# Six weight slots instead of five for the expert steps, and staging in blocks half as large

### Which function is being tuned?

```python
gprob = softmax(x @ rg_w + rg_b); gp, gidx = top_k(gprob, 1)     # 1 of 4 groups
sel = (x @ re_w + re_b) of that group
ew, eidx = top_k(softmax(sel), 2); ew = ew / ew.sum(-1)          # 2 of its 8 experts
hid = silu(einsum("nd,edf->nef", x, w_gate)) * einsum("nd,edf->nef", x, w_up)
out = einsum("nef,efd->nd", hid * gate[:, :, None], w_down)      # d = 1024, f = 256
h = layer_norm(ALPHA * h + out)
```

### What does the change do?

The ring gets a sixth slot, which lies partly in the room of the arena behind it; both are now one tensor. The staging buffers hold one contraction block (128x512 for each of three tiles) instead of two, there are four of them instead of three, and a step has 12 chunks instead of 6. Gate and up are each loaded by one transfer of 1 MB instead of two of 512 KB, and wait for the end of the gate and up products of the former expert, not for half of them. Experts are announced three loads late instead of two. The early loads are six, in an order of their own for each layer.

```diff
     SLOT = 3 * C * F
-    SLOTS = 5
+    SLOTS = 6
     EARLY = SLOTS
-    SHARED, H_SLOT = SLOTS - 2, SLOTS - 1
+    SHARED, H_SLOT, ARENA_SLOT = SLOTS - 3, SLOTS - 2, SLOTS - 1
...
-        UNIT = 2 * 2 * F
...
-        NCH = C // 2
+        UNIT = 2 * F
...
         CHUNK = (PER - 1) * UNIT
-        STAGED = 3
...
-        CHUNKS = NCH + FK
...
+        STAGED = 4
...
+        CHUNKS = C + 2 * FK
...
-        LAG = 2
+        MIX_LAG, LAG = 2, 3
+        assert LAG <= SLOTS - PER + 1
+        EARLY_ORDER = [(0, 1, 2, SHARED, ARENA_SLOT, H_SLOT), (0, ARENA_SLOT, 1, 2, SHARED, H_SLOT)]
...
-                for half in range(2):
-                    if upto is not None:
-                        wait_gate_up_used(layer, upto, half)
-                    at = half * KC * F
-                    for first, src in ((0, gate), (u, up)):
-                        sp.dma_start(s[:, first + at:first + at + KC * F], src[:, at:at + KC * F], **cond
-                                     ).then_inc(slot_loaded[r % SLOTS], 16)
+                if upto is not None:
+                    wait_gate_up_used(layer, upto)
+                sp.dma_start(s[:, 0:u], gate, **cond).then_inc(slot_loaded[r % SLOTS], 16)
+                sp.dma_start(s[:, u:2 * u], up, **cond).then_inc(slot_loaded[r % SLOTS], 16)
                 if upto is not None:
                     wait_down_used(layer, upto)
                 sp.dma_start(s[:, 2 * u:3 * u], down, **cond).then_inc(slot_loaded[r % SLOTS], 16)
...
+                elif place(n) == ARENA_SLOT:
+                    if layer == 0:
+                        sp.wait_ge(proj_done, 2 * NT)
+                    else:
+                        sp.wait_ge(b_mixed, C * len(NORM_PIECES))
+                    sp.wait_ge(state_out, 16 * (3 + 2 * layer))
...
+                for rank in EARLY_ORDER[layer]:
+                    n = SEQ_EXP[layer] + rank
+                    wait_free(layer, n)
+                    load_expert(layer, rank)
...
-                    for c in range(NCH):
-                        pe.wait_ge(dve_staged[l], CHUNKS * s + (c + 1))
-                        pe.wait_ge(act_staged[l], CHUNKS * s + (c + 1))
-                        for i in range(2):
-                            k = 2 * c + i
-                            for x in range(PER):
...
+                    for k in range(C):
+                        pe.wait_ge(dve_staged[l], CHUNKS * s + (k + 1))
+                        pe.wait_ge(act_staged[l], CHUNKS * s + (k + 1))
+                        for x in range(PER):
+                            own = slice(x * RT, (x + 1) * RT)
+                            w = gate_up_piece(rank, k) if x == 0 else buffer_of(k)[:, x - 1, :]
+                            ins = nc.tensor.matmul(ps[own, B_GU, :], xT_e[:, k, own], w, start=(k == 0), stop=(k == C - 1))
                         ins.then_inc(chunk_used[l], 1)
...
+                    for k in range(C):
+                        if not first or k >= STAGED:
+                            wait_buffer(s, k)
+                        for x in (1, 2):
+                            if k == 0:
+                                dve.wait_ge(weights_ready, ranks[x - 1] + (SEQ_EXP[l] + 1))
+                            ins = nc.vector.tensor_copy(as_gate_up(buffer_of(k)[:, x - 1, :]), gate_up_piece(ranks[x - 1], k))
+                        ins.then_inc(dve_staged[l], 1)
+                        if k == STAGED - 1 and not first:
+                            copy_y(before, second)
```

More of the change, by code:

```diff
@@ L89, in build_decoder_step @@
         ring_base = (nc.sbuf_base + 31) // 32 * 32
-        ring = sb("ring", [P, SHARED * SLOT + C * T + DIAGS * P + C * SB + NT * D + D])
+        RING = SHARED * SLOT + C * T + DIAGS * P + C * SB + NT * D + D
+        KC = C // 2
+        WORK = 4640
+        ARENA = 2 * C * T + 4 * KC * P + WORK
+        room = sb("room", [P, RING + ARENA])
+        ring, arena, slots = room[:, 0:RING], room[:, RING:RING + ARENA], room[:, 0:SLOTS * SLOT]
+        base = ring_base + 4 * RING
         assert C * T + DIAGS * P + C * SB >= SLOT
@@ L103, in build_decoder_step @@
         assert H_SLOT * SLOT + SLOT <= at + D
[L106 to L110, removed]
+        assert ARENA_SLOT * SLOT <= RING
         def rounded(name, shape, at):
@@ L226, in build_decoder_step @@
         FK = F // P
-        UNIT = 2 * 2 * F
-        assert FK * D == 2 * UNIT and C == 8 and FK == 2
-        NCH = C // 2
+        UNIT = 2 * F
+        assert DH == UNIT and C == 8 and FK == 2
         CHUNK = (PER - 1) * UNIT
-        STAGED = 3
-        staged = arena[:, 0:STAGED * CHUNK].rearrange("p (b x n) -> p b x n", b=STAGED, x=PER - 1)
-        CHUNKS = NCH + FK
-        BUFFER_OF = (2, 0, 1)
-        assert CHUNKS % STAGED == 0 and BUFFER_OF[(NCH - 1) % STAGED] == STAGED - 1
+        STAGED = 4
+        at = SLOTS * SLOT - RING
+        staged = arena[:, at:at + STAGED * CHUNK].rearrange("p (b x n) -> p b x n", b=STAGED, x=PER - 1)
+        at += STAGED * CHUNK
+        CHUNKS = C + 2 * FK
+        assert CHUNKS % STAGED == 0
         def buffer_of(c):
-            return staged[:, BUFFER_OF[c % STAGED]]
-        AHEAD = 5
-        at = STAGED * CHUNK
+            return staged[:, c % STAGED]
+        AHEAD = CHUNKS - C + 1
         x_rows, xT_e, y_rows = [arena[:, at + i * D:at + (i + 1) * D] for i in range(3)]
+        x_at_arena = at
         at += 3 * D
@@ L251, in build_decoder_step @@
         tail = ring[:, SHARED * SLOT:SHARED * SLOT + 6 * D]
-        picked = [tail[:, 2 * D * b:2 * D * (b + 1)] for b in range(3)] + [work[:, 2 * D * b:2 * D * (b + 1)] for b in range(2)]
-        at = (STAGED - 1) * CHUNK
-        assert at >= C * T
+        picked = [tail[:, 2 * D * b:2 * D * (b + 1)] for b in range(3)] + [arena[:, C * T + 2 * D * b:C * T + 2 * D * (b + 1)] for b in range(2)]
+        at = x_at_arena
+        assert at >= C * T + 4 * D
         gate_y = [[arena[:, at + (2 * t + c) * P:at + (1 + 2 * t + c) * P] for c in range(2)] for t in range(NT)]
-        assert at + 2 * NT * P <= ARENA - WORK
+        assert at + 2 * NT * P <= x_at_arena + 2 * D
         def z_bank(t):
@@ L417, in raw_chunk, with gate_up_piece, down_piece, as_gate_up @@
             return w[:, c * KC:(c + 1) * KC, p.col:p.col + P]
-        LAG = 2
+        MIX_LAG, LAG = 2, 3
+        assert LAG <= SLOTS - PER + 1
+        EARLY_ORDER = [(0, 1, 2, SHARED, ARENA_SLOT, H_SLOT), (0, ARENA_SLOT, 1, 2, SHARED, H_SLOT)]
         def slot(n):
[L422 to L435, removed]
+            return slots[:, place(n) * SLOT:(place(n) + 1) * SLOT]
+        slots_gu = slots.rearrange("p (s u k f) -> p s u k f", s=SLOTS, u=3, k=C)
+        slots_dn = slots.rearrange("p (s u k n) -> p s u k n", s=SLOTS, u=3, k=FK)
+        def gate_up_piece(rank, k):
+            return slots_gu[:, bass.ds(rank % SLOTS, 1), 0:2, k, :]
+        def down_piece(rank, k, half):
+            return slots_dn[:, bass.ds(rank % SLOTS, 1), 2, k, half * DH:(half + 1) * DH].rearrange("p s n -> p (s n)")
+        def as_gate_up(ap):
+            return ap.rearrange("p (o u f) -> p o u f", o=1, u=2)
+        DOWNS = [(C + 2 * k + half, k, half) for k in range(FK) for half in range(2)]
         def record(engine, s, first, n):
@@ L508, in load_expert @@
             def load_expert(layer, r, which=None, upto=None):
-                s = ring[:, r % SLOTS * SLOT:(r % SLOTS + 1) * SLOT]
+                s = slots[:, r % SLOTS * SLOT:(r % SLOTS + 1) * SLOT]
                 u = C * F
@@ L532, in wait_used, with wait_gate_up_used @@
                 sp.wait_ge(chunk_used[layer], steps_over * CHUNKS + (chunks - CHUNKS + AHEAD))
-            def wait_gate_up_used(layer, upto, half):
-                wait_used(layer, upto, NCH // 2 * (half + 1))
+            def wait_gate_up_used(layer, upto):
+                wait_used(layer, upto, C)
             def wait_down_used(layer, upto):
@@ L558, in load_router, with wait_free @@
                 sp.dma_start(lnp[:, 1, :], ln1_b[0].partition_broadcast(P)).then_inc(lnp_loaded, 16)
+            def wait_free(layer, n):
+                m = prior(n)
+                if place(n) == SHARED:
+                    sp.wait_ge(proj_done, 2 * NT * (layer + 1))
+                elif place(n) == H_SLOT:
+                    sp.wait_ge(x_stored, 16 * NT * (layer + 1))
+                    sp.wait_ge(state_out, 16 * (3 + 2 * layer))
[4 more added lines that the diff above has]
+                        sp.wait_ge(b_mixed, C * len(NORM_PIECES))
+                    sp.wait_ge(state_out, 16 * (3 + 2 * layer))
+                elif m is not None:
+                    if layer > 0 and m < SEQ_MIX[layer]:
+                        at = T_UPTO + m - SEQ_EXP[layer - 1]
+                        upto = sp.value_load(tab[0:1, at:at + 1], min_val=0, max_val=TILES)
+                        wait_down_used(layer - 1, upto)
+                    elif m >= SEQ_EXP[layer] - 2:
```

(101 more changed lines are left out.)

### What did one profiled run look like?

How to read it: one execution, slowest core, us unless ns; L and a number is a source line. 1 busy time by engine, 2 the same in 40 slices (tenths; PEclk the granted TensorE clock), 3 DMA queues, 4 the chain that set the end, 5 groups by cost and what they waited for, 6 DMA issues and landing times.

```text
span 1267.7 us, 18705 instructions
## 1 busy us (share of the span) xinstructions
PE 951.4 (75%) x6037; PEld 565.3 (45%) x6038; DVE 634.2 (50%) x1117; ACT 389.1 (31%) x575; POOL 199.1 (16%) x289
## 2 busy tenths in 40 slices
PE   6999999946654443698999899999736446699477
PEld 6999987832211111134577677645412111233123
DVE  2313146484432222463749999773463243376236
ACT  3221224114332222363322133440114223366220
POOL 5333323001110000123300000000001011123020
PEclk9999999967887776899999899999959777899789
DMA  9441111095998989985713112200568899999955
GB/s 282 120 148 67 67 56 63 34 358 208 394 413 305 409 318 344 365 322 186 271 32 133 28 67 94 69 12 34 204 259 320 339 398 331 415 410 358 337 180 216
DMA packets 90498, 284.26 MB, mean 224 GB/s; under 512 B 15243, under 2 KB 33887, under 8 KB 81055
## 3 DMA queue, kind: packets, MB, share of 16 engines
q1 hardware_dynamic: 76744, 242.64, 51.9%
q10 hardware_dynamic: 5383, 20.85, 4.7%
q0 software_dynamic: 8320, 20.09, 4.2%
HBM read 268.81 MB, written 22.54 MB: 230 GB/s over the span
## 4 chain that ended last, share of the span: by engine, by line
PE 59%; DMA 15%; DVE 12%; SPq 4%; issue 4%; ACT 3%; POOL 1%; ACTq 1%; DVEq 0%; POOLq 0%
PE ps L1350 16%; PE ps L1136 12%; DMA ring<-in_moe_w_down_dram 11%; PE ps L1369 7%; PE ps L1152 5%; PE ps L1184 5%; PE ps L1168 4%; PE ps L1261 2%; DVE arena L1965 2%; PE ps L1319 2%; DVE ring L1965 2%; SPq L523 2%; DMA arena<-x_rows_dram,now 1%; PE ps L1210 1%; ACT arena L720 1%
## 5 line engine op out<-in xcount | busy, mean ns | idle before, releaser
L1350 PE MATMUL ps<-ring,arena 128*32 x432 | 228.6, 690 | 191.4 <-ACT arena L720 182.1
L1805 DVE COPY arena<-ring 128x1024 f32 x216 | 137.2, 690 | 269.4 <-SPq L604 132.7
L1350 PE MATMUL ps<-arena 128*32 128x512 f32 x1296 | 228.8, 690 | 0.0
L1350 PEld LDWEIGHTS ps<-ring,arena 128*32 128x32 f32 x432 | 52.1, 125 | 357.4 <-issue 357.4
L720 ACT COPY arena<-ring 128x1024 f32 x108 | 109.3, 1045 | 299.8 <-SPq L604 182.2
L1152 PE MATMUL ps<-arena,ring 128*128 128x296 f32 x512 | 132.1, 420 | 7.1 <-DVE arena L1943 4.7
L1136 PE MATMUL ps<-hT_hi,w_hi 128*128 128x296 f32 x384 | 116.1, 302 | 8.4 <-PE ps L1136 6.8
L1152 PEld LDWEIGHTS ps<-arena,ring 128*128 128x128 f32 x512 | 98.5, 194 | 38.8 <-DVE arena L1943 5.1
L1136 PE MATMUL ps<-hT_hi,w_lo 128*128 128x296 f32 x384 | 114.5, 298 | 0.0
L1136 PE MATMUL ps<-hT_lo,w_hi 128*128 128x296 f32 x384 | 114.4, 298 | 0.0
L1369 PE MATMUL ps<-ring,arena 128*32 x216 | 97.6, 595 | 21.3 <-DVE arena L1829 21.3
(11 more groups left out here) (294 smaller groups left out, 1349.2 us busy)
## 6 DMA issues: line engine op xcount, KB each, us to landing
ring<-in_moe_w_gate_dram SPq DMA_DIRECT2D x128, 512.0 KB, 7.1
ring<-in_moe_w_up_dram SPq DMA_DIRECT2D x128, 512.0 KB, 8.4
ring<-in_moe_w_down_dram SPq DMA_DIRECT2D x64, 1024.0 KB, 11.2
ring<-in_sc_w_in_dram SPq DMA_DIRECT2D x12, 1024.0 KB, 12.5
ring<-y_rows_dram ACTq DMA_DIRECT2D x6, 1024.0 KB, 7.2
ring<-in_cf_w_pw_dram SPq DMA_DIRECT2D x4, 1536.0 KB, 16.2
ring<-in_sc_w_out_dram SPq DMA_DIRECT2D x2, 2048.0 KB, 7.7
x_rows_dram<-ring ACTq DMA_DIRECT2D x8, 512.0 KB, 2.6
```

Of the source, the lines that this page charges most:

```text
L1350: ins = nc.tensor.matmul(ps[own, B_GU, :], xT_e[:, k, own], w, start=(k == 0), stop=(k == C - 1))
L1805: last = nc.vector.tensor_copy(as_gu(buffer_of(c)[:, x - 1, :]), gu_chunk(ranks[x - 1], c))
```

### What were the times without the change?

| what | before |
|---|---|
| median of 3 runs, us | 1266.68 (1265.88 to 1269.77) |
| profiled execution: own time, us | 1269.5 |
| profiled execution: span, us | 1267.7 |
| TensorE products busy | 951.4 us, 75% |
| VectorE busy | 634.2 us, 50% |
| ScalarE busy | 389.1 us, 31% |
| mean granted TensorE clock | 0.884 |
| moved by DMA | 284.26 MB, mean 224 GB/s |
| chain that ended last | PE 59%, DMA 15% (down weights 11%), DVE 12% |

### What was predicted before the run?

The two expert stages decide, mostly bound by weight transfers. Gains of 17 and 13 us from busier engines plus 4 and 8 from early loads sum to 42, less 11 leaves about 31: 1236 us, between 1208 and 1262.

### Faster or slower?

Faster: a run takes 4.8% less time than it did.

The kernel with the change takes 1206.56 us (median of 4 runs, 1205.86 to 1208.56) against 1268.22 us before, measured beside it. The ratio is 0.9517, with a 95% interval of 0.9492 to 0.9541: 61.7 us less. The forecast was 1236 us, between 1208 and 1262.

What follows compares the result with a forecast made beforehand.

Steps and rivals of the forecast that it cites:

- step and load take turns on the chain: First expert stage: a down load lands, products follow, and the next load starts only when they have freed a slot.
- The load it showed for the turns: First expert stage: down load issued at 353.46, landing after 7.90 us, before products of 8.85 and 3.68 us.
- the densest stretch before: Over 1098 to 1181 us weights and products keep pace: share 0.98 at 382 GB/s, clock 0.97; no gain there.
- 17 and 13 us: Gains in the two expert stages from higher busy share: 242 us become about 225, 156 become about 143.
- later release of slots: Gate and up slots released once instead of by halves; one of three reasons for taking off 11 us.
- the 11 us that it took off: Deduction from the sum of 42 us for an expert waiting for products, later slot release and the saturated 83 us.
- 31 had been forecast: Net gain of the whole kernel: a sum of 42 us less 11 us, about 31.
- One expert more loaded ahead, worth 4 and 8 us: One expert more per layer (3.15 MB, 8.2 us) loaded before its stage; about 4 us in layer 0, then 8.
- Three late loads instead of two, named as half of the means: Expert stages: with the sixth slot, lets next transfers begin before the step frees its slots; 17 and 13 us together.
- waiting experts: Expert stages' end: up to one more expert waits for products when the last load lands; part of the 11 us.
- the saturated stretch: The 83 us over 1098 to 1181, share 0.98, said to gain nothing; part of the 11 us.
- Staging in smaller blocks, feared at 1.5 us a step on the other side: Rival: TensorE waits for staging in all 27 steps, 40 us against 31, kernel about 1276 us; slower 0.10.

### Why the prediction had the direction right and the size wrong

The main cause of the measured gain is the sixth slot as room to look ahead within the expert stage. With five slots and two late loads, all else changed, the kernel took 1250.78 us; with the sixth slot added and still two late loads, 1207.07 us: 43.7 of the 61.7 us. With five slots the loads that are under way land while a step still holds its slots, no further load can be issued (none between 377.76 and 394.34 us), and the transfer engines are busy for 0.91 to 0.93 of the time. With six slots enough is queued to keep them busy throughout (1.01 over 330 to 500 and 975 to 1095 us), and TensorE waits 46.2 us less before its gate and up products. The second cause is the whole transfer of 1 MB in place of two of 512 KB, worth 15.1 to 15.7 us.

- **What bounds the stages.** The prediction said that the transfers of the weights bound them, that step and load take turns on the chain, and that the transfer engines rest meanwhile. That they bound the stages held: the gain came out of TensorE's waits for weights, which fell from 188.7 to 129.9 us. The load it showed for the turns, at 353.46 us, does not show the rest, however: the engines were busy throughout 330 to 390 us and rested from 390 to 410 us (share 0.74).
- **The step that failed: 382 GB/s was taken for the most that the transfers reach.** The prediction let the busy share rise to that of the densest stretch before (382 GB/s at 0.98, over 1098 to 1181 us), which gave 17 and 13 us, and let that stretch gain nothing. But 382 was a mean, not a ceiling: the kernel before had itself moved 413 GB/s over the first 40 us of that stretch and 414 over 330 to 390 us. By the same sum with 414 GB/s in place of the higher share, from 344 and 338 GB/s, 242 and 156 us would have become about 201 and 127, some 41 and 29 us less; this is an estimate from these rows. Measured, the two stages lost 31.1 and 30.9 us.
- **The other part of the miss: the whole transfers were entered as a cost alone.** The prediction counted their later release of slots among the 11 us that it took off, and no gain. With the halves put back into the changed kernel it took 1221.62 us, and the kernel before with whole transfers alone 1252.95 instead of 1268.61 us: 15.1 and 15.7 us. Per busy share the weights come at 411 GB/s with whole transfers and at 394 to 398 with halves, both with six slots (415 / 1.01, 402 / 1.02, 406 / 1.02). Without these 15 us the time would have lain within the range. The rest of the miss is the ceiling's: with the halves put back the gain is still 46.6 us (from 1268.22 to 1221.62), where 31 had been forecast.
- **One expert more loaded ahead, worth 4 and 8 us.** Too much by a factor of five: with the sixth expert loaded only after the routing the kernel took 1208.89 us, 2.3 us more, which is hardly clear of the spread. At the start of a stage all slots are filled and the transfer engines rest for 29% to 42% of the time, so an early load there takes over idle time that a later one would have filled.
- **Three late loads instead of two, named as half of the means.** Not borne out: six slots with two late loads took 1207.07 us, within 0.5 us of the change.
- **The 11 us taken off** for waiting experts, the later release and the saturated stretch. Part of it is there: in the first layer the last down load is issued 43 us earlier (508.04 instead of 551.18 us), but the stage ends only about 30 us sooner (559.28 instead of 589.58 us), as the last steps are then bound by their products. No run measured the three by themselves.
- **Staging in smaller blocks, feared at 1.5 us a step on the other side.** It did not come: copies of half the size took 0.59 to 0.61 of the time, as forecast, a step with its weights there begins 12.8 us after the one before it in both kernels (1060.61 and 1073.40 us after, 1124.88 and 1137.65 before), and the new staging beside five slots left the time within 2.2 us, not clear of the spread. No run showed the price of 1.5 us.

The runs form a row in which one thing changes at a time: the kernel before, 1268.61; whole transfers added, 1252.95; the new staging and early loads, 1250.78; the sixth slot, 1207.07; the third late load, 1206.56 (the runs come from three sets, whose kernels before agree within 0.4 us). The steps of such a row add up by themselves. That the transfers and the slot do not overlap shows in the 15.7 us beside five slots and 15.1 beside six.

What stays open is why a whole transfer is faster: row length in the weights, transfer size and the number of transfers all change together. A run that kept the rows at 8 KB and split the partitions into two halves was to tell them apart, but moved only 226 to 229 GB/s. Nor was it tried how much a seventh slot would add, or whether the old staging would have held back the kernel with six slots.

### What carries over to other kernels?

Where loads and steps alternate on the chain and the transfer engines rest although weights are still to be loaded, count the buffers that a step holds at once (here up to four of five). A slot beyond these was worth 43.7 us in this kernel, an earlier issue or a deeper queue of announcements 2.3 and 0.5. Before taking a rate for a ceiling, cut the densest stretch into shorter windows: a mean of 382 GB/s hid 413 here. Read the rate beside the busy share, since a share of 1.02 went with anything from 226 to 422 GB/s in these runs. After such a change look at the tail, since a stage whose loads end 43 us sooner ends only 30 us sooner once the products bind.

### What did the runs show of the hardware?

Splitting a load of gate or up into two transfers of 64 partitions each, the lower halves of both before the upper ones, cost a third of the kernel: 226 to 229 GB/s at a busy share of 1.02, where whole transfers move 415 GB/s at 1.01 and halves along the row, as many and as large, 402 at 1.02. The Trainium skill's page "SBUF — State Buffer", section "Door 1: The DMA port swizzle", states that a transfer to partitions 0 to 63 reaches only half of the 16 ports, and one to partitions 64 to 127 the other half. Its section "Can I just issue two DMAs to hit both halves?" states that two such transfers serialize instead of filling both halves. The trace agrees: the rate fell to 0.55 of that of whole transfers, although the down weights, a third of the bytes, still went to 128 partitions at once. The busy share does not show it; it stays at 1.02 while nearly half of the rate is missing.

The Trainium skill's page "DMA: Bandwidth & Descriptors", section "Rules for kernel authors", asks for 128 partitions and at least 1 MiB in each transfer for the best rate. The trace agrees in direction: going from 512 KB to 1 MB raised the rate in use from 402 to 415 GB/s over 330 to 500 us, 3%, which was worth 15.1 us, and from 415 to 422 where the queue was full (330 to 390 us). As the rows grew from 4 to 8 KB with it, no run shows that the size alone does it.
